# A two-layer decoder step on one core: router and row store read the raw residual, and the norm of the expert layer enters per slot inside the experts

## The chip, the core and the metric

The kernel runs on one NeuronCore of a Trainium2 chip. TensorE (PE) multiplies into PSUM, VectorE (DVE) and ScalarE (ACT) do the elementwise work, GpSimd (POOL) and SyncE (SP) issue transfers, and POOL does some elementwise work too. Every engine runs its own list of instructions in order; semaphores join them. The metric is the device time of one execution in microseconds (us); lower is better.

## What is computed

264 tokens (256 of a prompt, 8 of samples) pass two layers of width 1024. Each layer is a norm, a mixer and a second norm with a feed-forward part; the first layer's is dense, the second's sends each token to two of eight experts. Cut to what the change touches:

```
def rmsnorm(x, g):
    return x * rsqrt(mean(x * x) + EPS) * g

h = rmsnorm(x, norm2_g[1])                 # per token: one number r = rsqrt(...), per column: g
logits = h @ router_w                      # 8 experts
top_v, top_i = top_k(logits, 2);  probs = softmax(top_v)
for e in range(8):
    out += gates[:, e:e+1] * ((silu(h @ w1[e]) * (h @ w3[e])) @ w2[e])
x = x + out
```

`w1`, `w3` are 1024 by 3584 for each expert, `w2` 3584 by 1024, all in fp32.

## The kernel before

The residual `xT` lies transposed in SBUF: 8 chunks of 128 columns, each 128 partitions by 264 tokens. Every product of weights is made of three: a value is split into a high part that the matmul takes exactly (`w_hi`, a Copy on ACT, L532) and a low part (`w_lo`, a subtraction on DVE, L873). Weights come from HBM in units of 1 MB into 6 slots `raw`; their parts lie in 3 slots. `hi(u)` on ACT waits until PE has used unit u-3, `lo(u)` on DVE until `hi(u)` is done, PE until `lo(u)` is done.

**Before the experts.** After the second mixer the residual is normalised: ACT squares 8 chunks (L576), PE sums them over partitions (L1499), ACT takes the root (L578), DVE its reciprocal (L912) and makes `hF` (L915). PE multiplies `hF` by the router's columns (L1751). DVE copies the logits and finds the two best (L1279 to L1297), PE counts how many tokens before each chose the same expert (L1772, L1775), DVE turns that into a slot of 128 per expert (L1303) and a 0/1 matrix `pick` (L1311), PE turns `pick` into token numbers per slot (L1784). Meanwhile PE transposes `hF` into rows (L1762), ACT copies them (L776) and stores them to a scratch in HBM; POOL gathers the 128 rows of an expert's slots from there (`xrow`, L470). PE transposes these (L1799) into two PSUM banks, ACT makes their high parts (`xg`, L787) and DVE their low parts (L1350).

**The experts.** A loop over blocks of 128 slots (one here), in it 8 experts of 7 steps, each step 6 units: four of `w1` and `w3` (512 columns), two of `w2`. Call the units of a step A to F. PE does A, B (`w1`), turns the last step's gated tile (L1839), does C, D (`w3`), E, F (`w2`, L1474 to L1476 again). ACT's order in a step is hi(A), hi(B), hi(C), hi(D), the copy of the turned tile (L812), the next silu (L807), hi(E), hi(F). DVE's is lo(A), the product of silu and `w3` part (`gate`, L1386), lo(B), lo(C), lo(D), the low part of the turned tile (L1391), lo(E), lo(F). In an expert's first step (0) the last expert's result goes back to the tokens, in step 1 the next expert's `pick` is made, at the end of step 2 DVE makes its token numbers (L1318) and POOL gathers its rows, in step 5 PE transposes them and ACT and DVE make `xg`, which the up products of the next expert read in step 6. I call this step 5 to 6 the boundary.

After the experts the last product, the last norm and the transposes of the output follow (L1361, L1937 to L1947).

Of the kernel before, what the change touches and what calls it, by code (L numbers as in the profile page):

```python
# [19 lines left out]
F32 = mybir.dt.float32  # L20
F32R = mybir.dt.float32r
I32 = mybir.dt.int32
# [17 lines left out]
TURN_BANK = [2, 3, 4, 7]  # L40
LOGIT_BANK = [0, 5, 6]
# [39 lines left out]
def trunk(nc, x_prompt, x_sample, state_hgrn, state_lru, state_conv, norm1_g, w_in, lower_bounds,  # L81
# [5 lines left out]
    with ctx:  # L87
# [30 lines left out]
        small = at("small", end("rw"), [232])  # L118
# [46 lines left out]
        h_row = at("h_row", end("hF"), [3, D])  # L165
        xrow = at("xrow", end("h_row"), [D])
# [15 lines left out]
        rt = at("rt", end("vb"), [16, 3, EXPERTS])  # L182
        blocks_i = at("blocks_i", end("rt"), [8], I32)
        place = at("place", end("blocks_i"), [3, EXPERTS + 1])
# [19 lines left out]
        tokid = small[:, 160:163]  # L204
# [6 lines left out]
        def sem(name):  # L211
# [8 lines left out]
        rw_landed = sem("rw_landed")  # L220
# [37 lines left out]
        stores_over, ht_turned, ht_copied, h_stored = (sem("stores_over"), sem("ht_turned"),  # L258
                                                       sem("ht_copied"), sem("h_stored"))
# [254 lines left out]
        def _(act):  # L514
# [89 lines left out]
            def mixer(l):  # L604
# [118 lines left out]
                if l == 0:  # L723
                    hi(FF_BASE)
                    hi(FF_BASE + 1)
# [38 lines left out]
            norm(3, lambda c: 16 + 8 * FF_STEPS + c + 1)  # L764
            for n in range(6):
                t, half = n // 2, n % 2
                rows = TOKEN_TILES[t][2]
                act.wait_ge(ht_turned, n + 1)
                if n == 0:
                    act.wait_ge(stores_over, 1)  # L770
                if n == 4:

                    act.wait_ge(margin_ready, 1)
                    act.activation(rt[:, 9, :, 0], rt[:, 8, :, 0], ACT.Exp
                                   ).then_inc(margin_exp, 1)
                act.activation(h_row[0:rows, t, 512 * half:512 * half + 512],  # L776
                               ps[0:rows, TURN_BANK[n % 4], :], ACT.Copy).then_inc(ht_copied, 1)
                if half == 1:
                    act.wait_ge(ht_copied, n + 1)
                    act.dma_start(h_dram[P * t:P * t + rows, :], h_row[0:rows, t, :]  # L780
                                  ).then_inc(h_stored, 16)

            def gather_high(it):
# [16 lines left out]
            act.wait_ge(blocks_ready, 1)  # L800
            nb = act.value_load(blocks_i[0:1, 0:1], min_val=1, max_val=3)
# [1178 lines left out]
```

## Time and profile before

| | |
|---|---|
| median of 3 runs | 1622.12 us (1621.41 to 1626.77) |
| profiled execution | 1628.45 us, its span 1626.7 us |
| busy share of the span | PE 95%, PE weight load 82%, DVE 79%, ACT 60%, POOL 9% |
| from HBM | 437.58 MB, 273 GB/s over the span |
| mean granted clock of PE | 0.968 |

The profile is one execution; times in it count from the start of its span. A busy PE is not a PE at its peak, since matmuls overlap in the records. "Idle before" is time that an engine stood still ahead of an instruction, and the releaser is what ended it.

### The profile page before, as it was taken

The numbers are of one execution on the slowest core, as the hardware profiler recorded it, in microseconds if no ns is written. First come the engines' busy times: TensorE is split into PE (matmuls) and PEld (weight loads), VectorE is DVE, ScalarE is ACT, GpSimd is POOL, SyncE is SP. The second block draws the span as 40 slices with busy tenths as digits, with TensorE's granted clock in tenths as the row PEclk, the third lists the DMA queues.
The fourth block names the chain that finished last, engine by engine and source line by source line (L and its number), as shares of the span: only waits on it lengthen the run. The fifth ranks groups of instructions, "written<-read, shape, count | busy, mean of one in ns | idle before, by whom it ended". The sixth has DMA issues, their size and how long they took to land.

```text
span 1626.7 us, 23700 instructions
## 1 busy us (share of the span) xinstructions
PE 1551.4 (95%) x8504; PEld 1330.3 (82%) x8504; DVE 1280.9 (79%) x1192; ACT 976.4 (60%) x832; POOL 148.4 (9%) x115
## 2 busy tenths in 40 slices
PE   7989899998999969999999999999999999999996
PEld 6989899998989858778788788787787787887884
DVE  6874666656575368989989989989989888888885
ACT  6463433334454256776776776676776676677672
POOL 2000560000000000200200200200200200200100
PEclk9997999999997879999999999999999999999999
DMA  9451676454433159999999999999999999999990
GB/s 305 141 169 37 215 229 203 155 179 132 155 107 109 53 204 339 366 359 344 366 361 336 359 364 340 364 368 338 355 370 346 349 366 341 349 366 351 344 388 29
DMA packets 216397, 445.21 MB, mean 274 GB/s; under 512 B 7568, under 2 KB 63304, under 8 KB 216352
## 3 DMA queue, kind: packets, MB, share of 16 engines
q1 hardware_dynamic: 208480, 421.72, 72.9%
q0 software_dynamic: 4960, 16.47, 3.2%
q10 hardware_dynamic: 2912, 6.42, 1.3%
q8 instruction: 29, 0.48, 0.1%
q14 instruction: 16, 0.13, 0.0%
HBM read 437.58 MB, written 7.06 MB: 273 GB/s over the span
## 4 chain that ended last, share of the span: by engine, by line
PE 73%; DVE 11%; issue 9%; ACT 4%; DMA 2%; ACTq 0%; DVEq 0%; POOLq 0%; SPq 0%
PE ps L1474 22%; PE ps L1476 21%; PE ps L1475 21%; DVE w_lo L873 7%; ACT w_hi L532 2%; PE ps L1646 2%; DMA raw<-in_moe_w_dram 1%; PE ps L1550 1%; PE ps L1839 1%; PE ps L1499 1%; DVE ex_g L1386 1%; DVE xT L1375 1%; ACT ex_silu L807 1%; PE ps L1799 0%; PE ps L1751 0%
## 5 line engine op out<-in xcount | busy, mean ns | idle before, releaser
L873 DVE TENSOR_TENSOR w_lo<-raw,w_hi 128x2048 fp32r<-128x2048 f32 x401 | 941.5, 2364 | 174.5 <-ACT w_hi L532 172.2
L532 ACT ACTIVATE w_hi<-raw 128x2048 fp32r<-128x2048 f32 x401 | 762.6, 1917 | 257.2 <-PE ps L1476 210.8
L1474 PE MATMUL ps<-w_hi,xg 128*128 128x512 f32 x896 | 360.6, 402 | 11.3 <-DVE w_lo L873 10.0
L1475 PE MATMUL ps<-w_lo,xg 128*128 128x512 f32 x896 | 352.4, 393 | 0.0
L1476 PE MATMUL ps<-w_hi,xg 128*128 128x512 f32 x896 | 352.3, 393 | 0.0
L1474 PE MATMUL ps<-h_hi,w_hi 128*128 128x264 f32 x736 | 216.1, 294 | 18.4 <-DVE h_lo L921 8.4
L1474 PEld LDWEIGHTS ps<-w_hi,xg 128*128 128x128 f32 x896 | 169.1, 189 | 55.9 <-DVE w_lo L873 22.2
L1476 PE MATMUL ps<-h_hi,w_lo 128*128 128x264 f32 x736 | 211.0, 287 | 0.0
L1475 PE MATMUL ps<-h_lo,w_hi 128*128 128x264 f32 x736 | 211.0, 287 | 0.0
L1476 PEld LDWEIGHTS ps<-w_hi,xg 128*128 128x128 f32 x896 | 168.8, 188 | 37.8
L1475 PEld LDWEIGHTS ps<-w_lo,xg 128*128 128x128 f32 x896 | 169.4, 189 | 33.0
L1474 PE MATMUL ps<-w_hi,gT 128*128 128x512 f32 x448 | 179.3, 400 | 2.2 <-DVE gT L1391 2.2
L1475 PE MATMUL ps<-w_lo,gT 128*128 128x512 f32 x448 | 176.9, 395 | 0.0
L1476 PE MATMUL ps<-w_hi,gT 128*128 128x512 f32 x448 | 176.8, 395 | 0.0
L1474 PEld LDWEIGHTS ps<-h_hi,w_hi 128*128 128x128 f32 x736 | 140.8, 191 | 23.7 <-issue 21.9
L1475 PEld LDWEIGHTS ps<-h_lo,w_hi 128*128 128x128 f32 x736 | 141.4, 192 | 0.2
L1476 PEld LDWEIGHTS ps<-h_hi,w_lo 128*128 128x128 f32 x736 | 140.8, 191 | 0.0
L1474 PEld LDWEIGHTS ps<-w_hi,gT 128*128 128x128 f32 x448 | 84.0, 187 | 27.1 <-DVE w_lo L873 9.2
L470 POOL DMA_INDIRECT xrow<-h_rows_scratch,slot_token x9 | 19.4, 2154 | 923.3 <-DVE slot_token L1318 773.4
L1476 PEld LDWEIGHTS ps<-w_hi,gT 128*128 128x128 f32 x448 | 84.0, 187 | 20.5
L1475 PEld LDWEIGHTS ps<-w_lo,gT 128*128 128x128 f32 x448 | 84.1, 188 | 17.9
L812 ACT ACTIVATE gT<-ps 128x512 fp32r<-128x512 f32 x56 | 33.6, 600 | 77.1 <-PE ps L1839 77.0
(299 smaller groups left out, 1604.9 us busy)
## 6 DMA issues: line engine op xcount, KB each, us to landing
raw<-in_moe_w_dram SPq DMA_DIRECT2D x336, 1024.0 KB, 6.0
raw<-in_ffn_w_dram SPq DMA_DIRECT2D x33, 1024.0 KB, 5.4
raw<-in_w_in_dram SPq DMA_DIRECT2D x24, 1024.0 KB, 5.9
raw<-in_w_out_dram SPq DMA_DIRECT2D x8, 1024.0 KB, 5.0
vb<-v_rows_scratch POOLq DMA_DIRECT2D x16, 256.0 KB, 5.1
out_dram<-hstate POOLq DMA_DIRECT2D x2, 2048.0 KB, 12.7
hstate<-in_state_hgrn_dram POOLq DMA_DIRECT2D x1, 2048.0 KB, 11.3
x_rows<-in_x_prompt_dram SPq DMA_DIRECT2D x1, 1024.0 KB
```

What stands on the lines that cost most here:

```text
L470: pool.indirect_dma_start(xrow[:, :], None, h_dram[:, :], bass.IndirectOffsetOnAxis(slot_token[:, 0:1], 0)).then_inc(xrow_landed, 16)
L532: act.activation(w_hi[:, s, :], raw[:, r, :], ACT.Copy).then_inc(hi_made, 1)
L807: act.activation(ex_silu[:, :], ps[:, 0, :], ACT.Silu).then_inc(silu_done, 1)
L812: act.activation(gT[:, 0, :, :].rearrange("p j n -> p (j n)"), ps[:, 2, :], ACT.Copy).then_inc(gT_hi, 1)
L873: dve.tensor_tensor(w_lo[:, s, :], raw[:, r, :], w_hi[:, s, :].bitcast(F32), ALU.subtract).then_inc(split, 1)
L1375: dve.tensor_tensor(xT[:, c, :], xT[:, c, :], ps[:, 5 + c % 2, 0:T], ALU.add).then_inc(added, 1)
L1386: dve.tensor_tensor(ex_g[:, :], ex_silu[:, :], ps[:, 1, :], ALU.mult).then_inc(g_done, 1)
L1474: pe.matmul(out, l_hi, r_hi, start=start, stop=False)
L1475: pe.matmul(out, l_hi, r_lo, start=False, stop=False)
L1476: return pe.matmul(out, l_lo, r_hi, start=False, stop=stop)
L1499: ins = pe.matmul(ps[:, NORM_BANK[n], 0:T], ones[:, :], sq[:, c, :], start=(c == 0), stop=(c == DC - 1))
L1646: ins = pe.matmul(ps[:, 5, out:out + 1], hstate[:, HEADS * b + h, :], zq[:, h, col:col + 1], start=True, stop=True)
```

## The change

The router's product reads `xT` and not `hF`; the gain `g` is multiplied once into the router's weights at the kernel's start. The rows stored for the gather are those of `xT`. The number r of a token is now made from the rows beside the router, is carried to the slots by a small product with `pick`, and enters in two places: as the per-partition scale of the silu and as a scalar in `gate`. The gain enters where `xg` is made, which takes one instruction per 128 columns, since g differs by chunk. The router's choice needs no r (it is positive), only the softmax's margin is multiplied by it. Router products are turned (8 rows by 264), the counts over tokens are two products and three adds on DVE, the first three units of the expert weights are split ahead of and within the router, table loads are placed by hand, and the loop over blocks is written as block 0 and, behind a test, a loop over further blocks. `small` grows by 32 words (128 bytes per partition), so that what lies behind it moves. `h_row`, `rt`, `place` and `blocks_i` lie elsewhere.

```diff
-TURN_BANK = [2, 3, 4, 7]
-LOGIT_BANK = [0, 5, 6]
+ROW_BANK = [5, 6, 3, 0, 1, 2]
...
-        small = at("small", end("rw"), [232])
+        small = at("small", end("rw"), [264])
...
-                if l == 0:
-                    hi(FF_BASE)
-                    hi(FF_BASE + 1)
+                nxt = FF_BASE if l == 0 else EX_BASE
+                hi(nxt)
+                hi(nxt + 1)
...
-            norm(3, lambda c: 16 + 8 * FF_STEPS + c + 1)
             for n in range(6):
...
+            act.wait_ge(ss_ready, 1)
+            scratch = sq[:, 4:8, :].rearrange("p c t -> p (c t)")
+            for n in range(6):
...
+                act.activation(scratch[0:rows, 512 * (n % 2):512 * (n % 2) + 512],
+                               ps[0:rows, ROW_BANK[n], :], ACT.Square,
+                               accum_out=row_ss[0:rows, t, half:half + 1]).then_inc(row_squared, 1)
+            act.sem_inc(sq_ready, DC)
+            have_table(ACT.Sqrt)
+            act.wait_ge(ss_ready, 2)
+            act.activation(rs, rs, ACT.Sqrt, bias=eps, scale=1.0 / D).then_inc(root_done, 1)
+            hi(EX_BASE + 2)
+            act.wait_ge(margin_ready, 1)
+            act.activation(rt[:, 9, :, 0], rt[:, 8, :, 0], ACT.Exp).then_inc(margin_exp, 1)
+            have_table(ACT.Silu)
...
             def gather_high(it):
...
-                    act.activation(xg[:, 0, 4 * half:4 * half + 4, :],
-                                   ps[:, 5 + half, :].rearrange("p (c n) -> p c n", c=4),
-                                   ACT.Copy).then_inc(xg_hi, 1)
+                    for c in range(4):
+                        k = 4 * half + c
+                        act.activation(xg[:, 0, k, :], ps[:, 5 + half, P * c:P * c + P], ACT.Copy,
+                                       scale=vecT[:, V_N2 + DC + k:V_N2 + DC + k + 1]
+                                       ).then_inc(xg_hi, 1)
...
-                    act.activation(ex_silu[:, :], ps[:, 0, :], ACT.Silu
+                    act.activation(ex_silu[:, :], ps[:, 0, :], ACT.Silu, scale=rslot
...
+            block_of_experts(0, True)
+            act.wait_ge(blocks_ready, 1)
+            nb = act.value_load(blocks_i[0:1, 0:1], min_val=1, max_val=3)
+            with act.If(nb > 1):
+                with act.Fori(1, nb) as b:
+                    block_of_experts(b, False)
...
-                    if l == 0 and c in (3, 5):
-                        lo(FF_BASE + (c - 3) // 2)
+                    if c in (3, 5):
+                        lo((FF_BASE if l == 0 else EX_BASE) + (c - 3) // 2)
...
-            norm(3, V_N2 + 8, split_it=False)
...
-            slot_tokens(0)
+            slot_tokens(0, first=True)
+
+            dve.wait_ge(row_squared, 6)
+            dve.tensor_tensor(rs, row_ss[:, :, 0], row_ss[:, :, 1], ALU.add).then_inc(ss_ready, 1)
...
+            lo(EX_BASE + 2)
+            dve.wait_ge(root_done, 4)
+            dve.reciprocal(rs, rs).then_inc(rs_ready, 1)
+            dve.wait_ge(rs_ready, 1)
+            dve.tensor_tensor(DD[:, :, 0], DD[:, :, 0], rs, ALU.mult).then_inc(margin_ready, 1)
+            dve.wait_ge(rs_done, 1)
+            dve.tensor_copy(rslot, ps[:, 7, T + 3:T + 4]).then_inc(rslot_ready, 1)
...
             def gather_low(it):
...
+                        dve.scalar_tensor_tensor(out=xg[:, 1, k, :],
+                                                 in0=ps[:, 5 + half, P * c:P * c + P],
+                                                 scalar=vecT[:, V_N2 + DC + k:V_N2 + DC + k + 1],
+                                                 in1=xg[:, 0, k, :].bitcast(F32), op0=ALU.mult,
+                                                 op1=ALU.subtract).then_inc(xg_lo, 1)
...
-                    dve.tensor_tensor(ex_g[:, :], ex_silu[:, :], ps[:, 1, :], ALU.mult
-                                      ).then_inc(g_done, 1)
+                    dve.scalar_tensor_tensor(out=ex_g[:, :], in0=ps[:, 1, :], scalar=rslot,
+                                             in1=ex_silu[:, :], op0=ALU.mult, op1=ALU.mult
+                                             ).then_inc(g_done, 1)
+
+                def next_slots(s, it):
+                    dve.wait_ge(g_done, START + s + 1)
+                    dve.wait_ge(rslot_found, it + 1)
+                    dve.tensor_copy(rslot, next_rslot).then_inc(rslot_ready, 1)
+                    dve.wait_ge(rslot_ready, it + 2)
...
             for c in range(DC):
-                pe.wait_ge(h_full, 3 * DC + c + 1)
-                for t, t0, n in TOKEN_TILES:
-                    ins = pe.matmul(ps[0:n, LOGIT_BANK[t], 0:EXPERTS], hF[:, c, t0:t0 + n],
-                                    rw[:, c, :], start=(c == 0), stop=(c == DC - 1))
+                pe.wait_ge(x_sum, 16 + 8 * FF_STEPS + c + 1)
+                ins = pe.matmul(ps[0:EXPERTS, 4, 0:T], rw[:, c, :], xT[:, c, :], start=(c == 0),
+                                stop=(c == DC - 1))
...
+            every = rt[:, 7, :, :].rearrange("p t e -> p (t e)")
+            pe.matmul(ps[:, 4, 324:348], before[:, :], every, start=True, stop=True)
+            pe.matmul(ps[:, 4, 348:372], ones[:, :], every, start=True, stop=True
+                      ).then_inc(pos_done, 1)
```

What it moves is seen in the order of instructions at three places. On ACT, from the last table load of the second mixer to the first high parts of gathered rows, these rows stand before (`sq` is the square of a chunk, `h_row` the rows for the store, `rt` the router's small values, `xg` the gathered rows):

```order
L524 ACTIVATE small<-small 128x1
L576 ACTIVATE sq<-xT 128x264 x8
L578 ACTIVATE rstd<-ps,small 128x264
L776 ACTIVATE h_row<-ps 128x512 x2
L780 DMA h_rows_scratch<-h_row 128x1024
L776 ACTIVATE h_row<-ps 128x512 x2
L780 DMA h_rows_scratch<-h_row 128x1024
L774 ACT_TABLE_LOAD
L774 ACTIVATE rt<-rt 128x3
L776 ACTIVATE h_row<-ps 8x512 x2
L780 DMA h_rows_scratch<-h_row 8x1024
L787 ACTIVATE xg<-ps 128x512 x2
```

and these now, behind the six copies and three stores of rows (two units of weights have been split ahead of those):

```order
L787 ACTIVATE sq,small<-ps 128x512 x2
L787 ACTIVATE sq,small<-ps 8x512
L530 ACT_TABLE_LOAD
L530 ACTIVATE small<-small 128x1
L793 ACTIVATE small<-small 128x3
L538 ACTIVATE w_hi<-raw 128x2048
L796 ACT_TABLE_LOAD
L796 ACTIVATE rt<-rt 128x3
L530 ACT_TABLE_LOAD
L530 ACTIVATE small<-small 128x1
L805 ACTIVATE xg<-ps,vecT 128x128 x8
L538 ACTIVATE w_hi<-raw 128x2048
```

The squares of the norm have moved from ahead of the router to behind the row store, and eight instructions stand where two made `xg`. On PE, from the router's last product to the gathered rows, before:

```order
L1762 MATMUL ps<-ident,hF 128x128 x16
L1772 MATMUL ps<-rt,before 128x8
L1772 MATMUL ps<-rt,ones 128x8
L1772 MATMUL ps<-rt,before 128x8
L1772 MATMUL ps<-rt,ones 128x8 x2
L1772 MATMUL ps<-rt,before 128x8
L1775 MATMUL ps<-rt,ones 128x8 x3
L1762 MATMUL ps<-ident,hF 8x128 x8
L1784 MATMUL ps<-small,pick 128x1 x3
L1799 MATMUL ps<-ident,xrow 128x128 x8
```

and now:

```order
L1823 MATMUL ps<-ident,xT 128x128 x8
L1823 MATMUL ps<-ident,xT 8x128 x4
L1831 MATMUL ps<-ident,logitT 128x8 x2
L1831 MATMUL ps<-ident,logitT 8x8
L1823 MATMUL ps<-ident,xT 128x128 x8
L1823 MATMUL ps<-ident,xT 8x128 x4
L1839 MATMUL ps<-rt,before 128x24
L1840 MATMUL ps<-rt,ones 128x24
L1848 MATMUL ps<-small,pick 128x1 x3
L1855 MATMUL ps<-small,pick 128x1 x3
L1869 MATMUL ps<-ident,xrow 128x128 x8
```

Nine counting products have become two, three transposes of the logits are new, all row transposes stand ahead of the counts, and three products that carry r to the slots stand ahead of the gathered rows. On DVE, at the boundary between two experts (in the loop over experts), before:

```order
L873 TENSOR_TENSOR w_lo<-raw,w_hi 128x2048
L1349 ISA
L1350 TENSOR_TENSOR xg<-ps,xg 128x512
L1349 REGISTER_ALU
L1350 TENSOR_TENSOR xg<-ps,xg 128x512
L872 ISA
L873 TENSOR_TENSOR w_lo<-raw,w_hi 128x2048
L1383 REGISTER_ALU
L1384 REGISTER_ALU
L1386 TENSOR_TENSOR ex_g<-ex_silu,ps 128x512
L872 REGISTER_ALU
L873 TENSOR_TENSOR w_lo<-raw,w_hi 128x2048
```

and now:

```order
L1400 SCALAR_TENSOR_TENSOR xg<-ps,vecT,xg 128x128 x4
L1399 REGISTER_ALU
L1400 SCALAR_TENSOR_TENSOR xg<-ps,vecT,xg 128x128 x4
L899 ISA
L900 TENSOR_TENSOR w_lo<-raw,w_hi 128x2048
L1434 REGISTER_ALU
L1435 REGISTER_ALU
L1437 SCALAR_TENSOR_TENSOR ex_g<-ps,small,ex_silu 128x512
L1442 REGISTER_ALU
L1444 COPY small<-small 128x1
L899 REGISTER_ALU
L900 TENSOR_TENSOR w_lo<-raw,w_hi 128x2048
```

Two instructions have become eight, and a copy of the next expert's r stands between `gate` and lo(B).

## Rows read from the trace of the kernel before

**Rows 1.** Busy time by stretch: start:end, length, PE, PEld, DVE, ACT, POOL, clock, DMA

```profile
545.30:586.40 41.10, 23.47 (x121) 20.73 (x121) 16.66 (x51) 12.63 (x16) 2.71 (x4) 0.61 0.17 59
620.00:1600.00 980.00, 973.22 (x4424) 785.31 (x4423) 872.71 (x565) 685.02 (x458) 81.27 (x38) 1.00 0.97 350
```

**Rows 2.** Waits of PE, 620 to 1600 us: total, times, longest

```profile
PE ps L1474 <- DVE w_lo L873: 2.6, 7, 0.4
PE ps L1474 <- DVE gT L1391: 2.2, 1, 2.2
```

**Rows 3.** Timeline of PE ahead of the experts: start, length, then the instruction

```profile
545.31 3.80 PE L1499 MATMUL ps<-sq,ones 128*128 128x264 f32 x16
552.13 7.31 PE L1751 MATMUL ps<-rw,hF 128*128 128x8 f32 x48 [3.03 <-DVE hF L915]
...
568.70 1.28 PE L1784 MATMUL ps<-small,pick 128*128 128x1 f32 x6
577.77 1.94 PE L1799 MATMUL ps<-ident,xrow 128*128 128x128 f32 x8 [7.80 <-DMA xrow<-h_rows_scratch,slot_token]
586.38 0.79 PE L1474 MATMUL ps<-w_hi,xg 128*128 128x512 f32 x1 [6.67 <-DVE w_lo L873]
```

**Rows 4.** Timeline of DVE in the router

```profile
560.14 0.18 DVE L1283 TENSOR_REDUCE rt<-rt 128x3 f32<-128x24 f32 x1
...
562.94 0.18 DVE L1297 TENSOR_TENSOR rt<-rt,small 128x24 f32<-128x24 f32 x1
...
567.29 0.18 DVE L1303 TENSOR_TENSOR place<-rt,ps 128x24 f32<-128x24 f32 x1 [3.96 <-PE ps L1775]
...
572.24 0.91 DVE L1340 MEMSET ps<- 128x1024 f32 x1 [0.21 <-issue]
```

**Rows 5.** Timeline of ACT: start, router, first expert step

```profile
7.62 0.18 ACT L552 ACTIVATION_READ_ACCUMULATOR sq<-x_rows 128x1 f32 x1
...
561.38 0.60 ACT L776 ACTIVATE h_row<-ps 128x512 f32<-128x512 f32 x1 [0.26 <-PE ps L1762]
...
594.80 1.28 ACT L807 ACT_TABLE_LOAD   x1 [0.98 <-PE ps L1476]
```

**Rows 6.** The chain that ended last, the gather: start, length

```profile
572.27 5.37 DMA xrow<-h_rows_scratch,slot_token
```

**Rows 7.** Timeline of ACT, DVE and PE at one boundary

```profile
830.18 1.09 ACT L787 ACTIVATE xg<-ps 128x512 fp32r<-128x512 f32 x2 [1.26 <-PE ps L1799]
...
833.10 2.29 DVE L873 TENSOR_TENSOR w_lo<-raw,w_hi 128x2048 fp32r<-128x2048 f32 x1 [0.26 <-ACT w_hi L532]
835.31 0.68 DVE L1386 TENSOR_TENSOR ex_g<-ex_silu,ps 128x512 f32<-128x512 f32 x1
835.91 4.54 DVE L873 TENSOR_TENSOR w_lo<-raw,w_hi 128x2048 fp32r<-128x2048 f32 x2
...
836.00 0.39 PE L1474 MATMUL ps<-w_hi,xg 128*128 128x512 f32 x1
```

**Rows 8.** Groups of ACT and DVE by shape: busy us, mean ns of one

```profile
L602 ACT ACTIVATE zr<-ps 128x264 f32<-128x264 f32 x8 | 3.1, 392 | 21.4 <-PE ps L1476 21.4
L615 ACT ACTIVATE lev<-ps,vecT 128x264 f32<-128x264 f32 x16 | 7.4, 482 | 5.5 <-PE ps L1613 5.5
...
L1213 DVE TENSOR_TENSOR xT<-xT,ps 128x264 f32<-128x264 f32 x16 | 6.1, 422 | 7.5 <-PE ps L1476 7.5
L915 DVE SCALAR_TENSOR_TENSOR hF<-xT,vecT,rstd 128x264 f32<-128x264 f32 x32 | 14.1, 487 | 0.1
```

**Rows 9.** Timeline of DVE and PE, units E and F of a step 6

```profile
845.06 6.83 DVE L873 TENSOR_TENSOR w_lo<-raw,w_hi 128x2048 fp32r<-128x2048 f32 x3 [1.26 <-ACT w_hi L532]
...
847.45 0.45 PE L1474 MATMUL ps<-w_hi,gT 128*128 128x512 f32 x1
```

**Rows 10.** Timeline of DVE in a step 3, beside POOL's elementwise work

```profile
908.68 9.92 DVE L873 TENSOR_TENSOR w_lo<-raw,w_hi 128x2048 fp32r<-128x2048 f32 x3
```

**Rows 11.** Timeline of PE behind the experts

```profile
1603.20 1.13 PE L1937 MATMUL ps<-pickT,y_f 128*128 128x264 f32 x4 [1.12 <-DVE y_f L1361]
```

More of the change, by code:

```diff
@@ L799, in _, with block_of_experts @@
             gather_high(0)
-            act.wait_ge(blocks_ready, 1)
-            nb = act.value_load(blocks_i[0:1, 0:1], min_val=1, max_val=3)
-            with act.Fori(0, nb) as b:
+            def block_of_experts(b, first):
                 def silu(s, w1_used):
@@ L844, in _ @@
                 s0 = b * (EXPERTS * EX_STEPS)
-                for j in range(4):
+                for j in range(3 if first else 0, 4):
                     hi(EX_BASE + j, s0)
+                act.wait_ge(rslot_ready, b * EXPERTS + 1)
                 silu(s0, s0 * RAW + (EX_BASE + 2))
@@ L1378, in _, with block_of_experts @@
             gather_low(0)
-            nb = dve.value_load(blocks_i[0:1, 0:1], min_val=1, max_val=3)
-            with dve.Fori(0, nb) as b:
+            def block_of_experts(b, first):
                 def gate(s, w3_used):
@@ L1443, in expert @@
                     gate(i, i * RAW + (EX_BASE + 2))
+                    next_slots(i, it)
                     lo(EX_BASE + 5, i)
                     turned_low(i)
-                for j in range(4):
+                for j in range(3 if first else 0, 4):
                     lo(EX_BASE + j, b * (EXPERTS * EX_STEPS))
@@ L1782, in slot_numbers @@
+            pe.wait_ge(chosen_ready, 1)
+            every = rt[:, 7, :, :].rearrange("p t e -> p (t e)")
+            pe.matmul(ps[:, 4, 324:348], before[:, :], every, start=True, stop=True)
+            pe.matmul(ps[:, 4, 348:372], ones[:, :], every, start=True, stop=True
+                      ).then_inc(pos_done, 1)
+            def slot_numbers(it, first=False):
                 pe.wait_ge(pick_ready, it * 3 + 3)
+                wide = 2 if not first else 1
                 for t in range(3):
-                    ins = pe.matmul(ps[:, 7, T + 2:T + 3], pick[:, t, :].bitcast(F32),
-                                    tokid[:, t:t + 1], start=(t == 0), stop=(t == 2))
+                    ins = pe.matmul(ps[:, 7, T + 2:T + 2 + wide], pick[:, t, :].bitcast(F32),
+                                    slot_of[:, t, 0:wide], start=(t == 0), stop=(t == 2))
@@ L1786, in slot_numbers @@
                 ins.then_inc(idx_done, 1)
+                if first:
+                    pe.wait_ge(rs_ready, 1)
+                    pe.wait_ge(idx_ready, 1)
+                    for t in range(3):
+                        ins = pe.matmul(ps[:, 7, T + 3:T + 4], pick[:, t, :].bitcast(F32),
+                                        slot_of[:, t, 1:2], start=(t == 0), stop=(t == 2))
+                    ins.then_inc(rs_done, 1)
             for count in (spread, g_turned, pickT_done):
                 pe.sem_inc(count, START)
-            pe.wait_ge(ht_copied, 4)
@@ L1791, in _ @@
-            slot_numbers(0)
+            slot_numbers(0, first=True)
             def turn_rows(it):
```

158 lines of the change are left out of this document (90 added, 68 removed).

## The prediction

> **What bounds the kernel now.** I read the busy time by stretch first. In the experts (620 to 1600 us) PE is busy 973.2 of 980 us at a granted clock of 1.00, which is 2.4 GHz; from 545.3 to 586.4 us, between the second mixer and the first expert product, it is busy 23.5 of 41.1 us at 0.61 [rows 1]. So there are two stages with different limits: a gap of 41 us in which a chain of small steps runs over four engines, and the experts, which are PE's. In the second the list of PE's waits names only 2.6 us for a `w_lo` (7 times, 0.4 at most) and 2.2 us once for the gated tile of the last step [rows 2]. The reader should see from this that a microsecond cut from the gap is a microsecond gained, and that one that DVE or ACT adds in the experts is lost only where it makes PE wait. There the cover is thin, and this decides the case.
>
> **The gap, step by step.** My own time line of the changed kernel starts at the same last matmul of the mixer, 545.3 us.
> Logits: 8 products of 264 columns in place of 8 sums of squares of 264 columns; those took 3.80 us [rows 3], so they end at 549.1 as the sums did. Gone behind them are root, reciprocal, the making of `hF` and 24 small products of 7.31 us [rows 3]. New are 12 transposes, a copy of 8 by 264, three transposes of logits and two copies; I take 2.2 us for all of it, so the choice starts at 551.3 and not at 560.14. From there to the chosen experts it is 560.14 to 563.12, 2.98 us as before [rows 4]: 554.3.
> Counts: DVE now waits 3.96 us for nine products [rows 4]; two are about 1.1. `place` has two more steps of 0.21, `pick` 0.7, the token numbers 1.28 [rows 3]. Slots are known at 558.6, and not at 570.0.
> Rows: the six copies of 0.60 [rows 5] now follow the transposes at once; the last store is issued at 554.4, and lands ahead of the slots. The gather took 5.37 us from its start [rows 6]. Here it started 2.3 us after the token numbers, held by the store [rows 3, 6]; I take 0.8, so it lands at 564.8, or at 566.3 with all of the 2.3.
> Norm: ACT squares six pieces of rows (0.60 as a copy, and a read of the accumulator of 0.18 each, overlapped [rows 5]), from 554.5 to 558.4. Then follow a table load of 1.28 [rows 5] and the root, 560.2; hi of the third weight unit, 562.1; DVE's lo of it (2.29 [rows 7]), 564.4; reciprocal and margin. PE carries r to the slots as it carried the token numbers, 1.28 [rows 3], to 566.0, behind it DVE makes the gates (six small steps, 1.3) and clears the banks (0.91 [rows 4] and 0.7 more), to 569.1.
> Gathered rows: PE turns them from 566.0 (1.94 [rows 3]); ACT's eight pieces end at 569.2, DVE's at 571.3.
> The first three weight units are split already, so PE begins at 571.4 and not at 586.38 [rows 3]: **-15.0 us**. What is late next is the chain over r, not the gather, which has 1.2 us to spare. Each step may be off by some tenths; I keep -17 to -13.
> Two table loads that the loop placed itself (1.28 [rows 5], one of them between PE's first products and the first silu) are gone; the second one's cover is DVE's lo, so I take -0.5 (0 to -1.3).
>
> **The boundary.** Before, two copies of 512 columns take 1.09 us, 0.60 each and 0.49 apart; ACT then makes hi(A), DVE waits for it and has lo(A) ready at 835.39, and PE takes it at 836.00 [rows 7]. That is 0.61 to spare. Then `gate`, then lo(B) from 835.91 to 838.18, and PE wants it four by 0.69 later at 838.75: 0.57 to spare.
> No row shows ACT or DVE with 128 columns and a per-partition factor from PSUM as here. From 264 columns (0.39) and 512 (0.60 [rows 5]) the slope is 0.84 ns a column, so 128 are 0.28; a per-partition operand cost 0.09 at 264 columns (0.48 against 0.39 [rows 8]). So a piece is 0.37, its successor starts 0.26 later, and eight take 2.2 us, 1.1 more than before. Low bound: no cost of the operand and full overlap, 1.7, or 0.6 more; high bound: no overlap and 0.1 for a semaphore each, 3.8, or 2.7 more. I take 1.1, since ACT overlapped the two pieces in this very place. DVE's eight pieces are covered by hi(A), for which DVE waits [rows 7].
> `gate` with a scalar costs 0.06 more (0.487 against 0.422 [rows 8]), and the copy of r with a wait ahead and behind some 0.3, both ahead of lo(B). So PE loses at B 1.1+0.06+0.3-0.57 = 0.9, a first part of it at A. The second boundary wait, in step 0, has `gate` in its chain too: 0.06. **0.95 us, seven times, +6.7** (0.4 to 2.0 each, +3 to +14). After the last expert's step 5 there is no slack at all, since PE stood 2.2 us for this chain already [rows 2]: 1.1+0.36 = +1.5 (0.6 to 2.5).
> The Trainium skill (ScalarE: Activation LUTs, What ACT_TABLE_LOAD costs) gives such an instruction 186 ns and 0.833 ns a column, 93 ns more for each per-partition operand, and lets successors overlap by 93 ns. By that eight pieces are 2.4 us, a boundary 1.2, and the whole sum 1.9 us higher than mine; the rows show the 93 ns at 264 columns, and no row here shows 128.
>
> **The rest of a step.** ACT makes the turned tile's copy, silu, hi(E) in this order, DVE lo(E) from 845.06, and PE starts E at 847.45, 0.1 after lo(E) [rows 9]: nothing to spare. The silu now has a per-partition scale, 0.09 [rows 8], and this goes to PE in the steps in which E hangs on this chain: by their timelines 2, 4 and 6, so 8+8+7 = 23 times, +2.1 (0 if the silu hides it, 3).
> In step 3 DVE runs without a break behind the token numbers, since three lo's take 9.92 us beside POOL and not 6.83 [rows 9, 10], and PE waits for it. The new copy of r and the dearer `gate` stand ahead of these lo's: 0.2 by eight experts, +1.6 (0 to 2).
> At the start DVE multiplies the router's weights once, 0.2. Behind block 0 come a load of a register, a test and a jump over the copied loop. On PE 1.12 us of waiting for the last product's input [rows 11] cover it, on DVE and ACT more. I take +0.3, together +0.5 (0 to 2.5).
> PE's waits name no wait for its own issue in 980 us with six jumps back over an expert's body; what they name is a `w_lo` and a tile [rows 2]. The Trainium skill (Runtime: NRT & Kernel Launch, Instruction fetch mechanics) holds that a taken branch beyond the fetched window stops for a fetch. By it the new jump forward would cost, and by the trace's backward jumps it doesn't; the sum would be at most 2 us higher, by the bound above.
> The wider `small` moves what lies behind it by 128 bytes. No instruction's shape hangs on it, and the weight tiles lie ahead of it: 0. Squares, `hF` and row copies that are dropped cost nothing elsewhere.
>
> **Sum.** -15.0 -0.5 +6.7 +1.5 +2.1 +1.6 +0.5 = -3.1 us. The profiled execution took 1628.45, so its like would take 1625.3; the median of the runs is 6.3 lower, and 1622.1-3.1 gives **1619.0 us**. With b for the loss at a boundary, and b+0.55 for the last expert's, the sum is -10.8 + 8b. A measurement of this kernel can tell some 0.3%, 4.9 us: faster than that needs b under 0.73, slower b over 1.96, and no change is b = 1.34.
>
> **Rivals.** *The pieces are cheap.* ACT's eight overlap fully and DVE's copy of r falls into an idle stretch: b = 0.4, and the silu's 0.09 hides in PE's queue. -10.8+3.2-2.1 = -9.7, 1612.4 us. For it speaks that DVE waits for ACT ahead of most lo's; against it that at A and B only 0.6 us are spare [rows 7]. Chance 0.36.
> *The pieces are dear.* Each of the eight waits for its predecessor's end and its semaphore, 0.47 a piece, at the head of step 6 on ACT: 2.7 more there, b = 2.5, +9.2, 1631 us, slower. It decides from b = 1.96 on, which is 2.1 us more on ACT. Against it the overlap of two pieces [rows 7]; for it, that eight waits on counters are there where two were. Chance 0.12.
> *The gap doesn't shrink as said.* The store lands or the gather starts late, so that the rows come 9 us later than in my line: -6 in place of -15, +6 in all, 1628 us. Against it, 1.2 us to spare at the gather and the short stores. Chance 0.04.
> *The jump must fetch* on PE behind block 0, at the end of the kernel, where 1.12 us cover it: at most 2 us more, 1621 us. Chance 0.15, all of it inside the forecast's.
> My forecast, within 0.3%, has 0.48: 1617.3 to 1622 is its core, and it reaches from -4.9 to +4.9. Range: the cheap case and the bounds of b below, 1611; above, the dear one cut at its near side, 1627.
>
> **What would show it.** Right: the first expert product at some 571 us; the distance from one expert to the next up by about 1.5; a wait of PE for `w_lo` at A and B of step 6, some 0.5 and 0.4; E of even steps later against the turned tile by 0.09; no table load in the first step. Wrong: the period unchanged (the cheap case), up by over 2 (the dear one), or the first product later than 574 (the gap).

## The result

The changed kernel takes 1635.99 us in the median of 9 runs (1631.87 to 1638.99), the kernel before 1622.75 (1620.83 to 1632.21, 9 runs on the same chip). The ratio is 1.0053, with a 95% interval of 1.0034 to 1.0072: slower by 5.5 to 11.7 us. The forecast was 1619.0, within 0.3%, and a range of 1611 to 1627.

The changed kernel's profiled execution took 1635.42 us, with a span of 1633.7; the span before was 1626.7. So this pair differs by 7.0 us and not by the 13 of the medians, since the profiled execution before was one of its long ones. Where the 7.0 lie can be read from the two traces at seven points (times in us from the start of each span):

| point | before | after | after minus before, added here |
|---|---|---|---|
| last matmul of the second mixer starts | 544.87 | 548.50 | +3.6 |
| first expert product | 586.38 | 575.27 | -14.7 |
| first piece of `xg` on ACT, boundary 1 | 703.93 | 692.37 | -0.5 |
| the same, boundary 7 | 1461.27 | 1463.53 | +13.8 |
| the same, boundary 8 (behind the last full expert) | 1587.50 | 1591.79 | +2.0 |
| last product of the experts | 1601.69 | 1609.02 | +3.0 |
| end | 1626.68 | 1633.65 | -0.4 |

The gap shrank as forecast. The experts took it back: from boundary 1 to 7 the period grew from 126.22 to 128.53 us, by 2.3 where the forecast's terms make 1.4.

The gap on PE in the changed kernel, by the timeline (start, duration, engine, line, operation, and in brackets the idle time ahead and what ended it); it answers to [rows 3]:

```profile
552.82 1.53 PE L1823 MATMUL ps<-ident,xT 128*128 128x128 f32 x12
554.28 0.31 PE L1831 MATMUL ps<-ident,logitT 8*128 8x8 f32 x3
...
558.06 0.40 PE L1839 MATMUL ps<-rt,before 128*128 128x24 f32 x2 [2.01 <-DVE rt L1327]
...
560.35 0.86 PE L1848 MATMUL ps<-small,pick 128*128 128x1 f32 x6 [1.66 <-DVE pick L1345]
567.89 1.44 PE L1855 MATMUL ps<-small,pick 128*128 128x1 f32 x6 [6.68 <-DVE small L1374]
569.19 1.95 PE L1869 MATMUL ps<-ident,xrow 128*128 128x128 f32 x8
575.27 0.76 PE L1541 MATMUL ps<-w_hi,xg 128*128 128x512 f32 x1 [4.13 <-DVE xg L1400]
```

Two long waits are left: 6.68 us for the norm's number r (L1374) and 4.13 us for the eight pieces of `xg`. The choice of experts no longer waits for the norm.

One boundary of the changed kernel, ACT, DVE and PE by the timeline; it answers to [rows 7]:

```profile
820.90 2.18 ACT L805 ACTIVATE xg<-ps,vecT 128x128 fp32r<-128x128 f32 x8 [1.26 <-PE ps L1869]
822.28 2.15 DVE L1400 SCALAR_TENSOR_TENSOR xg<-ps,vecT,xg 128x128 fp32r<-128x128 f32 x8
824.92 2.29 DVE L900 TENSOR_TENSOR w_lo<-raw,w_hi 128x2048 fp32r<-128x2048 f32 x1 [0.49 <-ACT w_hi L538]
827.13 0.75 DVE L1437 SCALAR_TENSOR_TENSOR ex_g<-ps,small,ex_silu 128x512 f32<-128x512 f32 x1
827.27 0.51 PE L1541 MATMUL ps<-w_hi,xg 128*128 128x512 f32 x1 [0.36 <-DVE w_lo L900]
827.91 0.15 DVE L1444 COPY small<-small 128x1 f32<-128x1 f32 x1
828.19 6.70 DVE L900 TENSOR_TENSOR w_lo<-raw,w_hi 128x2048 fp32r<-128x2048 f32 x3
830.53 0.50 PE L1541 MATMUL ps<-w_hi,xg 128*128 128x512 f32 x1 [0.19 <-DVE w_lo L900]
```

From the first piece of `xg` on ACT to lo(A) on DVE it is 4.02 us, where it was 2.92 [rows 7]: 1.10 more, as forecast. From `gate` to lo(B) it is 1.06 and was 0.60 [rows 7]. PE waits 0.36 at A and 0.19 at B, where the forecast said some 0.5 and 0.4.

PE's waits from 620 to 1600 us (us in all, times, the longest); it answers to [rows 2]:

```profile
PE ps L1541 <- DVE w_lo L900: 6.5, 21, 0.4
PE ps L1908 <- DVE ex_g L1437: 1.0, 1, 1.0
```

The waits for `w_lo` grew from 2.6 us [rows 2] to 6.5, by 3.9. The experts lost 16 us up to boundary 8. So three quarters of the loss are in no wait of PE that this view names. One part shows in the same view of PE's weight loads, whose waits for `w_lo` grew from 20.5 us to 29.5 (620 to 1580 us). Another part has to be looked for in PE's own pace. The groups by shape show that one: products with `xg` and with `gT` in the changed kernel, 700 to 1560 us (busy us, mean ns of one):

```profile
L1542 PE MATMUL ps<-w_lo,xg 128*128 128x512 f32 x751 | 296.5, 395 | 0.0
L1542 PE MATMUL ps<-w_lo,gT 128*128 128x512 f32 x373 | 147.8, 396 | 0.0
```

The same groups have 392 and 395 ns in a second profile of the kernel before (below). A product is no bigger than it was; each is 3 ns or 1 ns longer. Since products overlap in the records, the better measure is the distance from one product's start to the next one's, here taken from the second to the third of the three that make a value: 229.8 ns with `xg` before and 233.3 after, 233.3 and 234.2 with `gT`, as means over 400 to 820 pairs.

### The profile page after: what moved, and what is told of

Read it like the earlier page. It is cut to its first block, busy times and chain, and to the rows that moved or that the text cites. A ratio compares the mean times of both kernels' runs of the same rounds, so it can differ in the third digit from the quotient of the medians.

```text
span 1633.7 us, 23633 instructions
## 1 busy us (share of the span) xinstructions
PE 1555.0 (95%) x8451; PEld 1318.4 (81%) x8451; DVE 1288.3 (79%) x1264; ACT 989.3 (61%) x890; POOL 147.9 (9%) x115
## 4 chain that ended last, share of the span: by engine, by line
PE 69%; DVE 12%; issue 10%; ACT 6%; DMA 2%; DVEq 0%; ACTq 0%
PE ps L1541 21%; PE ps L1542 20%; PE ps L1543 20%; DVE w_lo L900 8%; ACT w_hi L538 3%; PE ps L1713 2%; DMA hstate<-in_state_hgrn_dram 2%; PE ps L1908 1%; DVE ex_g L1437 1%; PE ps L1617 1%; ACT xg L805 1%; DVE xT L1426 1%; PE ps L1566 1%; ACT ex_silu L824 1%; PE ps L1934 0%
## 5 line engine op out<-in xcount | busy, mean ns | idle before, releaser
L1541 PE MATMUL ps<-w_hi,xg 128*128 128x512 f32 x896 | 364.0, 406 | 11.5 <-DVE w_lo L900 6.9
L1543 PEld LDWEIGHTS ps<-w_hi,gT 128*128 128x128 f32 x448 | 84.7, 189 | 20.5
## 6 DMA issues: line engine op xcount, KB each, us to landing
hstate<-in_state_hgrn_dram POOLq DMA_DIRECT2D x1, 2048.0 KB, 11.3
```

Source lines behind the costliest of these rows:

```text
L1541: pe.matmul(out, l_hi, r_hi, start=start, stop=False)
L1543: return pe.matmul(out, l_lo, r_hi, start=False, stop=stop)
```

## The experiments

The first four were made to tell three things apart: the eight pieces, the factors r in the loop, and the shift by 128 bytes. The first reading had the shift delay the mixers' state load, and not the experts.

**Two pieces (two_pieces).** ACT and DVE take the tokens out of PSUM as before the change; the gain g is left out of the experts.

```
-    for c in range(4): act.activation(xg[:, 0, k, :], ps[:, 5 + half, P*c:P*c + P], ACT.Copy, scale=<g of chunk k>)
+    act.activation(xg[:, 0, 4*half:4*half + 4, :], ps[:, 5 + half, :], ACT.Copy)
     (and the same for DVE's low parts)
```

> The changed kernel with the gathered tokens taken out of PSUM in two pieces per engine, as before the change; the norm's gain is left out of the experts for that. Theory 1, the eight pieces are what the boundary pays: from one expert to the next the products come 128.5 - 1.25 = 127.3 us apart (the boundary's part of the +2.3 measured between the two profiles), TensorE's waits at units A and B of step 6 go back to nothing, and with 7 boundaries and the first gather the run is 9 to 10 us under the changed kernel, level with the kernel before to within 3 us. Rival, the period grows by the factors read in every step and the pieces are covered: the period stays at 128.3 to 128.5 and the run stays within 2 us of the changed kernel.

Measured: 0.9979 of the kernel before (0.9971 to 0.9988). The period is 127.32 us, 1.21 under the changed kernel's. PE's waits for `w_lo` are back at 2.6 us. Theory 1 holds: the pieces cost 1.2 us per expert. By the two ratios the run is some 12 us under the changed kernel, more than the 9 to 10 of theory 1. In the period 1.1 us over the kernel before remain.

**No r in the loop (no_r).** r is left out of the silu and of `gate`; the copy of r stays.

```
-    act.activation(ex_silu, ps[:, 0, :], ACT.Silu, scale=rslot)
+    act.activation(ex_silu, ps[:, 0, :], ACT.Silu)
-    dve.scalar_tensor_tensor(out=ex_g, in0=ps[:, 1, :], scalar=rslot, in1=ex_silu, ...)
+    dve.tensor_tensor(ex_g, ex_silu, ps[:, 1, :], ALU.mult)
```

> The changed kernel without the per-slot norm factor in silu and gate (it is left out of the experts; the copy that moves it on stays). Theory 1, each silu is 0.10 us longer and stands between the splits of units D and E, which have no slack, in all seven steps: the period falls from 128.5 by 7 x 0.10 to 0.14 = 0.7 to 1.0 us, the run by 5.5 to 8 us against the changed kernel. Rival of the prediction (every other step only, 0.3 us per expert): the run falls by 2 to 2.5 us. Rival, covered: no change.

Measured: 1.0029 (1.0018 to 1.0040); period 128.13, so the factors cost 0.40 us per expert. That is the prediction's own size (0.3 for the silus and a part of step 3's 0.2), and not the 0.7 to 1.0 of theory 1. By the two ratios the run is some 4 us under the changed kernel. Pieces and factors together are 1.6 us of the 2.3.

**Only the padding (before_pad).** The kernel before, `small` of 264 words for 232.

> The kernel before with the small values padded by 128 bytes and nothing else. Theory 1, the shift of what lies behind them delays the state load of the mixers (from 11.7 and 11.1 us to landing to 13.2 and 12.4) and with it the end of the first mixer by 1.5 to 2.8 us: TensorE waits about 1.2 us for the state in the first mixer, and the run is 2 to 4 us above the kernel before. Rival, how long the state load takes differs from run to run or comes from something else in the change: the load lands in 11 to 12 us, TensorE doesn't wait for it, and the run is within 2 us of the kernel before.

Measured: 1.0064 (1.0050 to 1.0078), some 10 us slower, with nothing changed but addresses. Both theories missed. The state load took 11.9 and 11.2 us, so it wasn't delayed; the time went in the experts, where the period is 127.12 us, +0.90. The products with `xg` and `gT` in this kernel, same view and stretch as above:

```profile
L1475 PE MATMUL ps<-w_lo,xg 128*128 128x512 f32 x758 | 299.8, 395 | 0.0
L1475 PE MATMUL ps<-w_lo,gT 128*128 128x512 f32 x377 | 149.6, 397 | 0.0
```

The waits of PE's weight loads for `w_lo`, 620 to 1580 us, are shorter in it than in the kernel before, which has the second line:

```profile
PEld ps L1474 <- DVE w_lo L873: 14.4, 31, 0.8
...
PEld ps L1474 <- DVE w_lo L873: 20.5, 54, 0.8
```

So PE waits less and is slower: nothing reaches it later than before, its own pace has changed.

**The kernel before, once more (before_again).**

> The kernel before once more, unchanged, for a second profile: its first one took 1628.45 us where the median of its runs is 1622. If the state load's 11.7 and 11.1 us to landing are the kernel's own they are seen again within 0.3 us; if they scatter, one of them is above 12. The expert period should be 126.3 us in either case, and the difference of the two profiles should lie ahead of the first expert, in the stretches at the 1.2 GHz clock.

Measured: 1626.17 us, one run; period 126.20. The state load took 11.8 and 11.5 us, the second 0.4 off the first profile's. Up to the last mixer matmul this profile and the first agree within 0.3 us (545.14 and 544.87); the difference lies behind it, 40.3 us for the gap where the first has 41.5, and 116.6 from there to boundary 1 where it has 117.6. The last of these is the clock's: behind the first expert product it stayed at 1.2 GHz for 3.3 us here and for 5.5 us in the first profile. The groups by shape that the last lines compare with:

```profile
L1475 PE MATMUL ps<-w_lo,xg 128*128 128x512 f32 x760 | 298.2, 392 | 0.0
L1475 PE MATMUL ps<-w_lo,gT 128*128 128x512 f32 x384 | 151.7, 395 | 0.0
```

**The change without the shift (noshift).** The 14 new words lie at the far end of the layout.

```
-    small = at("small", end("rw"), [264])
+    small = at("small", end("rw"), [232])
+    words = at("words", end("blocks_i"), [16])     # slot_of, rslot, next_rslot, row_ss
```

> The changed kernel with its 14 new words at the far end of the layout, so that every tile lies where it lay before the change. Theory 1, the places of the tiles pace TensorE: the products with xg start 229.5 ns apart again (233.4 in the changed kernel), those with gT 233.3, the expert period falls from 128.5 by 0.5 to 0.9 us to 127.6 to 128.0, and the run by 4 to 8 us against the changed kernel. Rival, the shift matters only ahead of the experts (the state load): the period stays at 128.5 and the run falls by 0 to 3 us.

Measured: 0.9999 (0.9985 to 1.0014); period 127.78. Theory 1 holds: the shift costs the changed kernel 0.75 us per expert, and without it the kernel is level with the kernel before. The run gained 0.54% against the changed kernel's ratio, about 9 us, with some 4 of uncertainty. The groups by shape, same view and stretch, are back at 392 and 395 ns:

```profile
L1543 PE MATMUL ps<-w_lo,xg 128*128 128x512 f32 x755 | 295.6, 392 | 0.0
L1543 PE MATMUL ps<-w_lo,gT 128*128 128x512 f32 x376 | 148.5, 395 | 0.0
```

**Where the operands lie (offsets).** Extra products behind the last expert, with next to no DMA (1 GB/s) and no other engine at work, 48 to a line. The first lines of the edit, and the one with `gT`:

```
L1933  for r in range(48): pe.matmul(ps[:, 0, :], w_hi[:, 0, 0:128],  w_lo[:, 1, 0:512], ...)
L1934  for r in range(48): pe.matmul(ps[:, 0, :], w_hi[:, 0, 8:136],  w_lo[:, 1, 0:512], ...)
L1935  for r in range(48): pe.matmul(ps[:, 0, :], w_hi[:, 0, 16:144], w_lo[:, 1, 0:512], ...)
...                                          (32 bytes more per line, up to L1948)
L1949  for r in range(48): pe.matmul(ps[:, 0, :], w_hi[:, 0, 0:128],  w_lo[:, 1, 16:528], ...)
L1950  for r in range(48): pe.matmul(ps[:, 0, :], w_hi[:, 0, 0:128],  w_lo[:, 1, 32:544], ...)
...                                          (64 bytes more per line, up to L1955)
L1962  for r in range(48): pe.matmul(ps[:, 0, :], gT[:, 0, r % 4, :], w_lo[:, 1, 0:512], ...)
```

> The kernel before with 30 groups of 48 extra products (128x128 weights, 512 columns, as in the experts) after the last expert, where no DMA and no other engine works; the groups differ in where the weights start, in steps of 32 bytes over 512, in where the moving operand starts, in steps of 64 bytes, and in the tile. Theory 1, where a weight tile starts sets by itself how fast it is loaded: groups differ by 3 ns and more in the spacing of their products, in a pattern of 256 bytes or a divisor of it, and xg's group shows 229.5 ns or so as in the loop. Theory 2, it is other engines' and DMA's accesses to the same memory that slow the loads, and the place only sets with whom they collide: all groups show one spacing within 1 ns, at or below 229 ns.

Measured, groups by line of that stretch (busy us of 48 products, mean ns of one):

```profile
L1936 PE MATMUL ps<-w_lo,w_hi 128*128 128x512 f32 x48 | 11.4, 396 | 0.0
...
L1962 PE MATMUL ps<-w_lo,gT 128*128 128x512 f32 x48 | 11.4, 395 | 0.0
...
L1939 PE MATMUL ps<-w_lo,w_hi 128*128 128x512 f32 x48 | 11.2, 392 | 0.0
L1947 PE MATMUL ps<-w_lo,w_hi 128*128 128x512 f32 x48 | 11.2, 392 | 0.0
...
L1960 PE MATMUL ps<-w_lo,xg 128*128 128x512 f32 x48 | 11.1, 391 | 0.0
L1952 PE MATMUL ps<-w_lo,w_hi 128*128 128x512 f32 x48 | 11.1, 389 | 0.0
...
L1941 PE MATMUL ps<-w_lo,w_hi 128*128 128x512 f32 x48 | 11.1, 389 | 0.0
L1933 PE MATMUL ps<-w_lo,w_hi 128*128 128x512 f32 x48 | 11.1, 389 | 0.0
```

In starts, first to last of the 48 and divided by 47 (the first column is the distance from the moving tile's start to the weight tile's start, modulo 256 bytes; all tiles of `w_hi` and `w_lo` start alike):

| distance, bytes | 0 | 32 | 64 | 96 | 128 | 160 | 192 | 224 |
|---|---|---|---|---|---|---|---|---|
| weights moved, ns per product | 226.7 | 233.2 | 233.4 | 234.2 | 232.5 | 233.4 | 229.0 | 233.4 |
| weights moved, 256 bytes further | 226.7 | 233.2 | 233.4 | 234.2 | 232.5 | 233.4 | 229.0 | 233.3 |
| moving tile moved | 227.1 | | 233.3 | | 232.5 | | 229.2 | |

Theory 2 is out. The pattern of theory 1 came, but not for its reason: the weight loads took 187 to 188 ns in every group, so a place doesn't make the load itself slower, and it is not where the weight tile starts that counts. The pattern repeats every 256 bytes. Moving the streamed tile by 64 bytes does what moving the weights by -64 does (distance 192), so it is the distance of the two that counts. And it is there on an otherwise idle core, so no other engine's access makes it. `xg` lay at distance 192 before and lies at 64 after (128 bytes further); `gT` at 224 and at 96. The table gives 229.0 and 233.4, 233.4 and 234.2; in the loop it was 229.8 and 233.3, 233.3 and 234.2.

**Only `xg` and what lies behind it (before_xg128).** The kernel before:

```
-    xg = at("xg", end("slot_token"), [2, DC, P], F32R)
+    xg = at("xg", end("slot_token") + 128, [2, DC, P], F32R)
```

> The kernel before with everything from xg on (xg, pick, pickT, ex_silu, ex_g, gT, y_ex, y_f) moved by 128 bytes, and all that lies ahead of xg, the mixers' h_hi and hstate included, left where it was. Theory 1, the distance from the weight tile to the moving tile decides, taken modulo 256 bytes: xg goes from 192 to 64 against w_hi and w_lo, gT from 224 to 96, the products come 233.4 and 234.2 ns apart, the period is 127.1 as with the padding, and the run is 6 to 10 us above the kernel before. Rival, it is the place of a tile ahead of xg that costs: spacing 229.5, period 126.2, within 2 us of the kernel before.

Measured: 1.0056 (1.0035 to 1.0076); period 127.12, the padding's to the digit shown. Theory 1 holds, and the place of the mixers' tiles has no part in the period.

**Distance 0 (before_aligned).** The kernel before, `xg` 64 bytes on and `pickT` moved behind `gT`, which puts both at distance 0.

> The kernel before with xg and gT at 0 modulo 256 bytes from w_hi and w_lo (xg 64 bytes on, pickT moved behind gT). Theory 1: the products with xg come 226.7 ns apart (229.5 now), those with gT too (233.3 now), which is 48 x 2.8 + 24 x 6.6 = 0.29 us per step and 2.0 per expert; of the 1.46 us that the padding's spacing adds up to, 0.90 reached the period, and by that share the period falls by 1.25 to 125.0 us and the run by 8 to 10 us. Rival, the splits on VectorE are the bound already: spacing within the units falls as said, but TensorE waits longer for w_lo, the period stays above 125.8 and the run gains less than 4 us.

Measured: 0.9977 (0.9959 to 0.9996); spacing 227.8 and 227.6 ns, period 125.18. The period fell by 1.04 of the 1.25 of theory 1. The run gained 1 to 7 us and not the 8 to 10 of theory 1, where seven periods make 7.3; its runs scatter from 1614 to 1627 us. In its profile 1.5 us of the gain are lost again in the last expert, which takes 15.68 us and not 14.19, with a fall of the clock that is told below.

**The factors out of the loop (rows_scaled).** No shift, two pieces; g is put on the residual ahead of the row turns, r on the gathered rows.

```
+    for c in range(DC): act.activation(hF[:, c, :], xT[:, c, :], ACT.Copy, scale=<g of chunk c>)   # row turns read hF
+    ... pe.transpose(<row bank>, xT[...])                   # once more, raw, for the squares
+    act.activation(xrow, xrow, ACT.Copy, scale=rslot)       # in step 5, ahead of hi(A)
-    silu(..., scale=rslot), gate with scalar=rslot, the copy of r at the boundary
```

> As noshift, and the two factors moved out of the expert loop: the gain goes in ahead of the row turns (eight ScalarE copies of the residual, 0.42 to 0.48 us each, while ScalarE waits for the logits), the rows are turned a second time without it for the squares (24 more turns on TensorE, about 3 us, where it waits for the routing), the per-slot factor is put on the gathered rows by one ScalarE pass of about 1.1 us in step 5 of each expert, where ScalarE waits 1.1 us for a slot, and the tokens leave PSUM in two pieces as before the change. Theory 1, the loop's whole growth is the eight pieces, the factors and the places: the period is back at 126.3 to 126.5 us, the gap keeps 13 to 15 us of its gain, and the run ends 10 to 14 us under the kernel before, 1608 to 1613 us. Rival, the pass over the gathered rows or the second turns are on the path: the period is 127 us or above, or the gap gives back 2 us and more, and the run ends 3 to 8 us under the kernel before.

Measured: 0.9924 (0.9910 to 0.9938), 12.4 us under the kernel before, 1614.83 us. The period is 126.03, and the gap 25.9 us. Theory 1 holds. ACT at step 5 and at the boundary, by the timeline:

```profile
797.02 1.15 ACT L829 ACTIVATE xrow<-xrow,words 128x1024 f32<-128x1024 f32 x1
798.05 1.91 ACT L540 ACTIVATE w_hi<-raw 128x2048 fp32r<-128x2048 f32 x1
800.80 1.92 ACT L540 ACTIVATE w_hi<-raw 128x2048 fp32r<-128x2048 f32 x1 [0.83 <-PE ps L1545]
...
815.47 1.09 ACT L811 ACTIVATE xg<-ps 128x512 fp32r<-128x512 f32 x2 [1.26 <-PE ps L1880]
816.45 1.92 ACT L540 ACTIVATE w_hi<-raw 128x2048 fp32r<-128x2048 f32 x1
```

The pass over the rows takes the place of ACT's wait for a slot of `w_hi`: hi(A) starts without one, and hi(B) again waits for PE.

**Both (rows_aligned).** `rows_scaled` at distance 0.

> rows_scaled with xg and gT at 0 modulo 256 bytes from w_hi and w_lo. Theory 1: spacing 226.7 ns for both, the period falls from 126.0 by 1.25 to 124.8 us, the run by 8 to 10 us against rows_scaled, which is 20 to 23 us under the kernel before. Rival, VectorE's splits are the bound: period 125.6 or above, 12 to 16 us under the kernel before.

Measured: 0.9879 (0.9859 to 0.9900), 1606.24 us, some 20 us under the kernel before; period 125.07. This is the fastest of all. Theory 1 holds, with 0.96 of its 1.25 us per expert. Its groups by shape, 700 to 1560 us:

```profile
L1545 PE MATMUL ps<-w_lo,xg 128*128 128x512 f32 x771 | 300.7, 390 | 0.0
L1545 PE MATMUL ps<-w_lo,gT 128*128 128x512 f32 x384 | 149.8, 390 | 0.0
```

All kernels side by side (the period is from ACT's first piece of `xg` at boundary 1 to that at boundary 7, divided by 6):

| kernel | distance of `xg`, `gT` | spacing, ns | boundaries 1 and 7, us | period, us |
|---|---|---|---|---|
| before | 192, 224 | 229.8, 233.3 | 703.93, 1461.27 | 126.22 |
| before_pad | 64, 96 | 233.2, 234.2 | 704.42, 1467.16 | 127.12 |
| before_xg128 | 64, 96 | 233.2, 234.3 | 706.68, 1469.38 | 127.12 |
| before_aligned | 0, 0 | 227.8, 227.6 | 704.93, 1455.99 | 125.18 |
| after | 64, 96 | 233.3, 234.2 | 692.37, 1463.53 | 128.53 |
| noshift | 192, 224 | 229.1, 233.3 | 691.81, 1458.48 | 127.78 |
| two_pieces | 64, 96 | 233.1, 234.2 | 688.59, 1452.53 | 127.32 |
| no_r | 64, 96 | 233.2, 234.1 | 688.64, 1457.42 | 128.13 |
| rows_scaled | 192, 224 | 229.6, 233.2 | 689.46, 1445.62 | 126.03 |
| rows_aligned | 0, 0 | 227.8, 227.9 | 684.39, 1434.79 | 125.07 |

## Why the prediction was wrong

**The step that failed.** "The wider `small` moves what lies behind it by 128 bytes. No instruction's shape hangs on it, and the weight tiles lie ahead of it: 0." The second half is the error: in the up and down products it is `xg` and `gT` that are loaded as weights, `w_hi` and `w_lo` stream past, and moving one against the other changes the pace. A step has 48 products with `xg`, each 3.5 ns more by the table above (233.3 for 229.8), and 24 with `gT`, 0.9 more: 0.19 us, 1.33 per expert. Of that 0.75 reached the period in the changed kernel and 0.90 in the kernel before, and the rest is taken up by waits that got shorter: those of the weight loads for `w_lo` fell from 20.5 us to 14.4 with the padding (620 to 1580 us). Over the experts this is 6 to 7 us. The padding alone made the kernel before 8 to 13 us slower.

The Trainium skill (TensorE: Matmul & The Clock Gate, Step-by-step: what each phase is for) says that loading the next tile's weights takes no read bandwidth from the running product, because the two have ports of their own. These runs agree so far that the load fits between two products: it takes 188 ns and the products stand 227 to 234 apart. They don't agree that the two are independent, for the same load beside the same stream costs 7.5 ns more or less with the distance of their addresses.

**The gap: right.** Forecast -15.0, -17 to -13; measured -14.7 against the first profile. The two other profiles of the kernel before with these addresses have gaps of 40.3 and 40.8 us, against which it is -13.6 and -14.0. The chain over r was what was late next, as said: the 6.68 us of PE's wait. The first product came at 575.27 and not at 571, because the mixer ended 3.6 us later in this execution.

**That +3.6 us ahead of the gap** is within what executions of one program differ there. The last mixer matmul starts at 544.87, 545.14 and 542.05 in three profiles of one program (the kernel before, twice, and the kernel with extra products, the same up to there), at 547.20 and 546.84 in before_xg128 and before_aligned, which run the same instructions up to there, and at 548.50, 545.71 and 544.94 in three of the changed program (after, two_pieces, no_r, also the same up to there), 548.69 in noshift. My first reading, that the shift delays the state load, fell with before_pad: 11.9 and 11.2 us there, 13.2 and 12.4 after, 11.3 and 11.6 in no_r with the same shift. The means are 545.2 and 547.0; whether a part of these 1.8 us is the change's is open.

**The boundary and the rest of a step: right.** Forecast 0.95 a boundary, three silus of 0.09 and 0.2 in step 3, together 1.42 per expert; without the shift the period is +1.56. The eight pieces take 2.18 us (2.2 said), the silu 0.68 (0.09 more said; it was 0.59), `gate` 0.75 (0.06 more said; it was 0.68). Two of the terms were undone alone: the pieces gave back 1.21 with the shift in place, the factors 0.40. So the pieces cost some 0.3 more than their part of the 0.95, and the factors a little less than said.

**The last expert: mis-sized by the clock.** Forecast +1.5; measured +3.0 (17.23 us from boundary 8 to the last product, 14.19 before). In the changed kernel the granted clock fell to 1.2 GHz in the middle of these products (windows; the third column from the right is PEclk in shares of full speed, and the counts in brackets are instructions):

```profile
1595.00:1602.00 7.00, 3.46 (x16) 2.34 (x16) 6.42 (x8) 4.39 (x4) 0.00 (x0) 1.00 0.00 1
1602.00:1605.50 3.50, 3.48 (x8) 2.74 (x9) 0.00 (x0) 0.27 (x2) 0.00 (x0) 0.51 0.01 2
1605.50:1609.00 3.50, 3.50 (x16) 2.82 (x15) 0.00 (x0) 0.00 (x0) 0.00 (x0) 1.00 0.03 7
```

At 0.51 PE starts 8 products in 3.5 us, at 1.00 it starts 16: about 1.6 us lost. In the kernel before the same stretch has 1.00, and its last expert took 14.19 us:

```profile
1597.70:1601.20 3.50, 3.50 (x16) 2.81 (x15) 0.00 (x0) 0.00 (x0) 0.00 (x0) 1.00 0.00 0
```

The same fall is in seven more of the twelve profiles. before_pad has it (0.53 from 1604 to 1607.5) and there the last expert takes 15.77 us; before_xg128 doesn't have it (1.00 from 1606.7 to 1610.2) and takes 14.21. With 1.6 taken off, the changed kernel's last expert is +1.4, the forecast's size. two_pieces, which has the fall as well, takes 16.14, so the eight pieces cost 1.09 there, and 1.1 was said. The forecast had no term for the clock.

**The table loads are gone, what they gave is not shown; the jump: right.** ACT loads no table in the first step. From the first product to boundary 1 it is 0.5 us less, but this is not the table loads': the clock was at 1.2 GHz for the first 5.5 us of this stretch before and for 2.8 now. The second profile of the kernel before, with 3.3 us of it, takes 116.6 us, and the changed kernel 117.1. noshift, with 3.3 us too, takes 116.4. So the terms of this stretch sum to next to nothing without the shift, as they do in the forecast (-0.5 for the tables, some +0.4 for silus and step 3), and none of them is shown alone. PE's wait behind block 0 is what it was [rows 11]:

```profile
1610.54 1.13 PE L2013 MATMUL ps<-pickT,y_f 128*128 128x264 f32 x4 [1.13 <-DVE y_f L1412]
```

**The sum, again.** The forecast's -3.1, with 5.3 for the shift (7 times 0.75) and 1.6 for the clock, makes +3.8. The measured ratio says +5.5 to +11.7. The change without the shift came out level, -2.4 to +2.3 us, where -3.1 and 1.6 make -1.5. So the two terms account for the sign and for 6.9 of the 11.7 us between the forecast and the middle of the measured range. The clock's 1.6 is from one profiled execution, and how often it falls in the others is not on record. The rest, at least 1.7 us, is not settled; executions of one program differ by more than that ahead of the experts.

**The rivals.** The dear pieces, which would have made the run slower, did not happen: 0.27 us a piece and not 0.47. The prediction's sign for them, a period up by over 2, did come (+2.3), but 0.75 of it is the shift; the pieces are 1.21. Slower came from a mechanism that no rival named.

## What to carry to other kernels

A change that adds some words to a small tile moves every tile behind it, and that alone cost 0.6% here, and distance 0 gave 0.2 to 0.5%: compare with a copy that has only the shift before anything else is explained, and for products of this shape put the two operands at a multiple of 256 bytes from each other. When a stage gets slower and its named waits don't account for it, compare the mean duration of the same instruction in both profiles; 3 ns on 4000 products is up to 12 us, of which 6 to 7 reached the time here. A factor that enters per token or per column costs least where an engine waits anyway (here the residual ahead of the row turns, and the gathered rows a step early: the period was 126.03 us, and 126.22 in the kernel before), not in the instruction that the next stage waits for.

## What the runs showed of the hardware

The distance from the loaded weights to the streamed operand, modulo 256 bytes, sets the pace of back-to-back products of 128x128 by 512 columns at 2.4 GHz: 226.7 to 227.1 ns at 0, 229.0 at 192, 232.5 at 128, 233.2 to 234.2 at the five others tried, on an idle core. The weight loads took 187 to 188 ns in all of them. Why the distance counts these runs don't show.

The clock fell to 1.2 GHz for some 3.4 us in the last expert's products in eight of the twelve profiles. Ahead of it PE had stood still in its wait for the last expert's gated tile: for 2.2 us in before_pad, and for 1.0 and 2.6 us in the changed kernel. But before and before_xg128 have the same wait of 2.2 us and stayed at 2.4 GHz, so the length of this wait alone doesn't decide it. What does is open here.
